# Expert rows added into the residual rows in DRAM by the scattering DMAs

## The edit

The DRAM tensor now holds one row per token (two halves) and 128 rows more. The residual rows are written to it once the first two gathers have landed. Scatters add to it; an empty slot adds to the spare row of its own partition instead of being skipped. Each scatter waits for the one before it. At the end the sums are read back straight into `rows_tok`, and `sum_rows` is gone. Of the zeroing in the first stage, only the spare rows are left.

```diff
-                if c in (20, 24, 28, 32):
-                    r = c - 20
+                if c == 20:
                     sp.wait_ge(pad_r, 4)
-                    sp.dma_start(y_dram.rearrange("(p r) d -> p r d", p=P)[:, r:r + 4, :],
-                                 junk[:, :].unsqueeze(1).to_broadcast([P, 4, HALF])).then_inc(moe["prepared"], 16)
+                    sp.dma_start(y_dram[2 * T:2 * T + P, :], junk[:, :]).then_inc(moe["prepared"], 16)
...
-        y_dram = nc.dram_tensor("expert_rows", (2 * TOP * T, HALF), F32, kind="Internal").ap()
+        y_dram = nc.dram_tensor("token_rows", (2 * T + P, HALF), F32, kind="Internal").ap()
...
             load_gate_up(sp, 2, 2)
+            for b in range(2):
+                sp.wait_ge(gathered[b], 16)
+            sp.dma_start(y_dram[0:2 * T, :].rearrange("(t p h) d -> p t (h d)", p=P, h=2), x1_tok).then_inc(moe["x_rows"], 16)
...
         def load_rows(sp, t):
-            sp.dma_start(y_tok[:, t, :, :].rearrange("p j d -> p (j d)"),
-                         y_dram[2 * TOP * P * t:2 * TOP * P * (t + 1), :].rearrange(
-                             "(p r) d -> p (r d)", r=2 * TOP)).then_inc(y_in[t], 16)
+            sp.dma_start(rows_tok[:, t, :], y_dram[2 * P * t:2 * P * (t + 1), :].rearrange("(p h) d -> p (h d)", h=2)).then_inc(
+                y_in[t], 16)
...
-            link(dve.tensor_scalar(scatter_row[:, :], scatter_row[:, :], 2.0, half, ALU.mult, ALU.add))
+            dve.wait_ge(moe["tables"], 1)
+            link(dve.tensor_scalar(scatter_row[:, :], gather_row[:, :], const[:, K_TOK:K_TOK + 1], float(2 * T), ALU.subtract,
+                                   ALU.min))
+            link(dve.tensor_scalar(scatter_row[:, :], scatter_row[:, :], const[:, K_TOK:K_TOK + 1], None, ALU.add))
...
             dve.sem_inc(moe["drained"], 1)
-            for t in range(TT):
-                sum_rows(dve, t)
-
-        def sum_rows(dve, t):
-            dve.wait_ge(y_in[t], 16)
-            dve.tensor_tensor(rows_tok[:, t, :], y_tok[:, t, 0, :], rows_tok[:, t, :], ALU.add).then_inc(moe["pair"], 1)
-            dve.wait_ge(moe["pair"], 2 * t + 1)
-            dve.tensor_tensor(rows_tok[:, t, :], y_tok[:, t, 1, :], rows_tok[:, t, :], ALU.add).then_inc(moe["pair"], 1)
...
             dve.wait_ge(moe["spread"], t + 1)
-            dve.wait_ge(moe["pair"], 2 * t + 2)
+            dve.wait_ge(y_in[t], 16)
...
-                if not isinstance(n, int) or n >= 2:
+                if isinstance(n, int):
+                    pool.wait_ge(moe["x_rows"], 16)
+                    if n == 1:
+                        pool.wait_ge(scattered[0], 16)
+                else:
                     pool.wait_ge(scattered[b], (n - b) * 8)
+                    pool.wait_ge(scattered[1 - b], (n + b) * 8)
...
                 pool.indirect_dma_start(y_dram[:, :], bass.IndirectOffsetOnAxis(ap=s_cur[b][:, 0:1], axis=0), y_row[b], None,
-                                        bounds_check=2 * TOP * T - 1, oob_is_err=False).then_inc(scattered[b], 16)
+                                        bounds_check=2 * T + P - 1, compute_op=ALU.add).then_inc(scattered[b], 16)
```

More of the change, by code:

```diff
@@ L263, in program @@
         xg = [ar1[:, 24576 + b * 512:24576 + b * 512 + 512] for b in range(2)]
-        y_tok = hx_[:, :].rearrange("p (t j d) -> p t j d", t=TT, j=TOP)
         hot_of = [stat_mean[:, :], stat_std[:, :]]
@@ L953, in act_block1 @@
                 if t == 0:
-                    act.wait_ge(moe["prepared"], 64)
+                    act.wait_ge(moe["prepared"], 16)
                 act.activation(junk[:, :], x1_tok[:, t, 0:HALF], ACT.Square, accum_out=stat(R_A, t)).then_inc(rsq_r, 1)
@@ L1143, in program @@
             "h_tok", "h_dram", "scale", "exp_in", "exp", "onehot", "rank", "pos", "table",
-            "tables", "x_t", "x", "gu", "act", "prod", "h_t", "h", "y", "pass", "done", "begun", "sums", "drained", "pair", "prepared", "hot", "spread", "gu_half")}
+            "tables", "x_t", "x", "gu", "act", "prod", "h_t", "h", "y", "pass", "done", "begun", "sums", "drained", "x_rows", "prepared", "hot", "spread", "gu_half")}
         gathered = [sem(f"moe_gathered{b}") for b in range(2)]
@@ L1722, in scatter @@
                 pool.indirect_dma_start(y_dram[:, :], bass.IndirectOffsetOnAxis(ap=s_cur[b][:, 0:1], axis=0), y_row[b], None,
-                                        bounds_check=2 * TOP * T - 1, oob_is_err=False).then_inc(scattered[b], 16)
-            pool.wait_ge(moe["prepared"], 64)
+                                        bounds_check=2 * T + P - 1, compute_op=ALU.add).then_inc(scattered[b], 16)
+            pool.wait_ge(moe["prepared"], 16)
             pool.wait_ge(idx_r, 1)
@@ L1747, in pool_moe @@
             pool.sem_inc(moe["done"], 1)
-            pool.wait_ge(moe["prepared"], 80)
+            pool.wait_ge(moe["prepared"], 32)
             for b in range(2):
```

## The program it belongs to

```python
# first block, after the two branches
x = x + (g_a * y_a + g_b * y_b) @ w_out + b_out
h = rms_norm(x, norm_ffn_g)
x = x + hierarchical_moe(h, ...)     # 32 experts, 2 per token
x = rms_norm(x, norm_final_g)
# second block
x = x + 0.5 * swiglu(rmsnorm(x, g_ffn1), w1_gate, w1_up, w1_down)
...

# the mixture, for token t with its two chosen experts e and weights w_e
out[t] = sum over e of w_e * ((silu(h[t] @ w_gate[e]) * (h[t] @ w_up[e])) @ w_down[e])
```

## Where the time went without the edit

| | |
|---|---|
| median of 3 runs | 2006.96 us (2005.65 to 2008.64) |
| profiled execution | 2007.4 us, span 2005.5 us |
| granted TensorE clock, mean | 0.994 |
| PE, DVE, ACT, POOL busy | 96%, 47%, 27%, 10% |
| HBM read, written | 348.29 MB, 19.40 MB |
| software (GpSimd) DMA queue | 5680 packets, 8.03 MB |

### Its profile

How to read it: one execution, slowest core, us unless ns; L and a number is a source line. 1 busy time by engine, 2 the same in 40 slices (tenths; PEclk the granted TensorE clock), 3 DMA queues, 4 the chain that set the end, 5 groups by cost and what they waited for, 6 DMA issues and landing times.

```text
span 2005.5 us, 24664 instructions
## 1 busy us (share of the span) xinstructions
PE 1925.7 (96%) x8895; PEld 1347.4 (67%) x8896; DVE 941.4 (47%) x1464; ACT 545.8 (27%) x835; POOL 196.0 (10%) x236
## 2 busy tenths in 40 slices
PE   7999999999997899998999999999999999999998
PEld 6888887885332233333788888886656688888886
DVE  4998983434111111113644443346796444454423
ACT  4234435331000000000522222233337642222222
POOL 2000000001111112111000000001237300000000
PEclk9999999999999999999999999999999999999999
DMA  6444232287999999999333332334110033333332
GB/s 201 153 139 126 84 99 91 79 361 301 424 426 426 427 427 396 417 427 379 105 95 94 99 99 95 92 93 112 55 58 7 12 95 94 94 94 106 102 95 74
DMA packets 153190, 358.70 MB, mean 179 GB/s; under 512 B 31756, under 2 KB 89537, under 8 KB 127898
## 3 DMA queue, kind: packets, MB, share of 16 engines
q1 hardware_dynamic: 147418, 349.64, 47.7%
q0 software_dynamic: 5680, 8.03, 1.1%
q10 hardware_dynamic: 16, 0.00, 0.0%
HBM read 348.29 MB, written 19.40 MB: 183 GB/s over the span
## 4 chain that ended last, share of the span: by engine, by line
PE 78%; SPq 8%; DVE 5%; DMA 4%; ACT 2%; issue 2%; POOL 1%; ACTq 0%; DVEq 0%
PE psum L508 15%; PE psum L510 15%; PE psum L509 15%; PE psum L1343 7%; SPq L1209 6%; PE psum L649 5%; PE psum L650 5%; PE psum L651 5%; PE psum L1353 4%; DMA expert_down_third<-in_w_expert_down_dram 2%; DMA arena<-in_w_expert_down_dram 2%; PE psum L2130 1%; PE psum L386 1%; PE psum L2163 1%; DVE arena L2485 1%
## 5 line engine op out<-in xcount | busy, mean ns | idle before, releaser
L503 DVE TENSOR_TENSOR w_lo<-w_raw,w_hi 128x1024 fp32r<-128x1024 f32 (+1 forms) x232 | 284.8, 1228 | 573.5 <-ACT w_hi L498 573.4
L508 PE MATMUL psum<-h_hi,w_hi 128*128 128x512 f32 x1240 | 487.9, 393 | 2.9 <-DVE w_lo L503 1.1
L510 PE MATMUL psum<-h_hi,w_lo 128*128 128x512 f32 x1240 | 483.1, 390 | 0.0
L509 PE MATMUL psum<-h_lo,w_hi 128*128 128x512 f32 x1240 | 483.0, 389 | 0.0
L498 ACT ACTIVATE w_hi<-w_raw 128x1024 fp32r<-128x1024 f32 (+1 forms) x232 | 245.0, 1056 | 864.7 <-PE psum L510 647.0
L508 PEld LDWEIGHTS psum<-h_hi,w_hi 128*128 128x128 f32 x1240 | 233.0, 188 | 55.6 <-issue 5.2
L509 PEld LDWEIGHTS psum<-h_lo,w_hi 128*128 128x128 f32 x1240 | 233.0, 188 | 49.2 <-issue 1.7
L510 PEld LDWEIGHTS psum<-h_hi,w_lo 128*128 128x128 f32 x1240 | 232.8, 188 | 48.6
L1343 PE MATMUL psum<-arena,w_raw 128*64 128x512 f32 x800 | 181.7, 597 | 13.4 <-DMA arena<-in_w_expert_up_dram 12.6
L1006 DVE SCALAR_TENSOR_TENSOR arena<-arena,vec 128x512 f32<-128x512 f32 x240 | 162.5, 746 | 1.0 <-ACT arena L834 1.0
L1478 ACT ACTIVATE w_raw<-psum 128x256 f32<-128x256 f32 x36 | 13.8, 383 | 462.0 <-PE psum L1343 462.0
(11 more groups left out here) (338 smaller groups left out, 2052.2 us busy)
## 6 DMA issues: line engine op xcount, KB each, us to landing
arena<-in_w_expert_gate_dram SPq DMA_DIRECT2D x44, 1024.0 KB, 23.2
arena<-in_w_expert_up_dram SPq DMA_DIRECT2D x44, 1024.0 KB, 26.3
arena<-in_w_expert_down_dram SPq DMA_DIRECT2D x22, 2048.0 KB, 28.9
w_raw<-in_w_in_dram SPq DMA_DIRECT2D x44, 512.0 KB, 3.7
w_raw<-in_w_gate_dram SPq DMA_DIRECT2D x88, 256.0 KB, 2.8
w_raw<-in_w_up_dram SPq DMA_DIRECT2D x88, 256.0 KB, 3.0
w_raw<-in_w_down_dram SPq DMA_DIRECT2D x44, 512.0 KB, 3.6
expert_down_third<-in_w_expert_down_dram SPq DMA_DIRECT2D x10, 2048.0 KB, 27.8
```

Source lines behind the costliest of these rows:

```text
L503: eng.tensor_tensor(wlo[:, s, :, 0:n], raw[:, slot, :, 0:n], whi[:, s, :, 0:n].bitcast(F32), ALU.subtract).then_inc(w_lo, 1)
L508: eng.matmul(o, w_h, x_h, start=first, stop=False)
L509: eng.matmul(o, w_h, x_l, start=False, stop=False)
L510: return eng.matmul(o, w_l, x_h, start=False, stop=last)
```

## Forecast, written ahead of the run

Weight transfer was taken to bind the expert stage, so added DMA work is paid almost in full: 5 + 11.5 + 21 - 4 = about +33 us, less a few for dips: +30, 2037 us; range 2016 to 2065 us.

## Timing with the edit

Change in run time: +1.4%.

| | before | after |
|---|---|---|
| median | 2007.8 us (4 runs, 2005.65 to 2008.96) | 2036.47 us (4 runs, 2033.03 to 2036.9) |
| ratio to before, 95% interval | | 1.0141 [1.0129, 1.0153] |
| profiled execution, span | 2007.4 us, 2005.5 us | 2033.03 us, 2031.2 us |
| HBM read, written | 348.29, 19.40 MB | 346.19, 17.56 MB |
| software DMA queue | 5680 packets, 8.03 MB | 7856 packets, 13.12 MB |

What follows compares the result with a forecast made beforehand.

Steps and rivals of the forecast that it cites:

- the read of the destination: Expert stage: an adding scatter must also read its destination; if engines pay as for any transfer, 8.9 MB, 21 us.
- A price by DMA: Rival for adding with empty slots skipped: each adding scatter holds engines about 1 us longer; time within 4 us of 2036.
- The empty rows: Expert stage: every scatter now writes all 128 rows, 8.9 MB, 4.9 MB more than before, adding 11.5 us.
- The residual rows written to DRAM: Expert stage: 2.1 MB written, issued once the weight stream is saturated, adding 5 us.
- The serial order of the scatters: Expert stage: costs nothing unless a landing, 6.4 us, grows beyond the 13 to 15 us of a pass.
- The tail: After the last weights: read-back halves, eight VectorE sums vanish, next weights come earlier; last sums start about 4 us sooner.
- such dips: Expert stage: dips in the weight stream have room for added work, a few us off, from about +33 to +30.

## Afterwards

### Why the prediction was right

**The main cause.** The weights of the experts pass through the same 16 DMA engines as the scatters, and these engines are full for nearly the whole stage. The change makes each scatter dearer to them in two ways: it adds, and it sends the rows of empty slots too. With both taken back, and everything else of the change kept, the kernel took 2006.4 us, the same as before (2007.5 us). With all rows written but not added it took 2012.5 us, and with the adding as well 2036.5 us. So 6.1 us are the bytes of the empty rows and 24.0 us are the adding. The adding alone is most of the 28.7 us that the change cost. In the other order: adding the filled rows alone costs 14.4 us, and adding the empty ones too 15.7 us. Skipping the empty slots would have given back more than half of the loss.

**What the adding costs the engines.** The prediction took the read of the destination as a transfer like any other: 8.9 MB at 427 GB/s, 21 us. The software queue's own time grew by 25.8 us (59.4 against 33.6 us for the same 13.12 MB), and the run by 24.0 us. The profile counts no bytes for these reads. The rates bear them out. DMA view, over the expert stage of the kernel that overwrites all rows (475.1 to 925.1 us) and of the kernel after (473.6 to 947.1 us):

```profile
DMA packets 29798, 190.81 MB, mean 424 GB/s; under 512 B 4600, under 2 KB 4600, under 8 KB 8352
```

```profile
DMA packets 31917, 191.09 MB, mean 404 GB/s; under 512 B 4572, under 2 KB 4572, under 8 KB 10436
```

With the reads of the 33 adding scatters in that stretch, 33 x 0.262 = 8.65 MB, the second is (191.09 + 8.65) MB / 473.5 us = 422 GB/s, about the rate of the first. That the engines truly read the destination at this price is the reading that fits; only the total was measured. A price by DMA does not fit: with the empty rows skipped, as many scatters add, and the queue's time falls by 25.3 us (34.1 against 59.4 us). The Trainium skill, "DMA: Bandwidth & Descriptors", section "Issuing engines are not separate DMA queues", says that DMAs started by different engines all run on the same 16 DMA engines and interleave. This trace agrees: while GpSimd's scatters added, the rate of the stage, nearly all of it SyncE's weights, was about 400 GB/s in place of 425.

**The empty rows.** The prediction gave their writes 11.5 us, from 4.9 MB. The queue moved 5.09 MB more and took 12.1 us more engine time, so the size was right. By the medians it was 6.1 us on the path, by the stage of the two profiled executions 7.3 us (450.0 against 442.7 us), since the weight stream had room. DMA view of the expert stage, kernel that skips and overwrites (474.2 to 916.9 us), then the one that writes all rows:

```profile
GB/s 383 425 424 420 424 426 426 426 427 425 427 427 425 426 427 425 426 427 428 425 426 429 426 426 426 427 426 416 412 308 388 427 425 427 427 425 427 427 426 425
```

```profile
GB/s 382 426 421 425 424 427 426 426 424 427 427 428 425 426 427 428 427 425 426 428 424 430 425 428 427 425 428 425 429 406 401 425 426 426 428 426 425 429 426 425
```

The dip in the 28th to 31st slice, where SyncE waits up to 16.4 us for TensorE to free a weight slot, is almost gone in the second: that much of the added work cost nothing, about 3.5 us by the rates. The prediction took off 3 us for such dips.

**The residual rows written to DRAM.** Predicted at 5 us, because the stream was thought to be saturated when they are issued. It was not yet: in the kernel after they were issued at 472.8 us and had landed at 480.4 us, and the stage's next weights were issued only at 477.3 us. The first 11 us of the stage moved 219 GB/s in the kernel before, and 383 GB/s in the kernel that skips and overwrites, with this store. The stage grew by 1.1 us with the store and the serial order in it. This term was too large by about 4 us; the adding, 3 us above its 21 us, made up for most of that. The stage began 0.7 to 2.2 us earlier in the four new kernels, which the prediction did not have, and which made them faster still. That is no more than the spread of runs of one kernel (3.6 us over 16 runs of the kernel before), so it may be chance; whether the missing zeroing in the first stage does it was not tried alone.

**The serial order of the scatters.** Predicted at nothing unless a landing outlasts a pass. A landing grew from 6.4 to 9.1 us, below the 13 to 15 us of a pass. GpSimd first waits for the earlier scatter's landing, then for the rows that VectorE has weighted. The view of the scatter's index tile in the kernel after (what GpSimd's idle time ended with: us in all, times):

```profile
  DMA token_rows<-w_raw,scatter_now: 186.7, 33
  DVE w_raw L1649: 158.5, 34
```

Before each of the 34 scatters it still waited for VectorE's rows, after the earlier scatter had landed, so the order delayed none of them.

**The tail.** Predicted 4 us shorter, measured 3.7 us: the next layer's weights queue behind 2.1 instead of 4.2 MB, and eight sums of VectorE are gone. Before, the sums ended at 949.7 us and the weights came into use at 949.9 us, so that either alone would have held the end nearly as long; no run removes only one. The last sums began 4.4 us after the first spreading matmul, 8.2 us before.

**The sum.** Predicted +30 us, measured +28.7 us by the medians and +25.7 us by the two profiled executions. The mechanism held, and the largest term, the adding, was nearly right (21 for 24.0 us). Two terms were too large on the path, the empty rows' writes (11.5 for 6.1 us) and the store (5 for 1 us), together by over 9 us. The 3 us taken off for dips and the 3 us missing from the adding covered most of that. That the total came within 2 us is in part luck.

**Open.** The adding of the filled rows alone, with the empty ones skipped, lengthened the stage by 15.9 us (458.6 against 442.7). The queue's time grew by 12.6 us there, and the destination bytes, 3.8 MB at 427 GB/s, give 9 us. The DMA views of the two stages (packets, MB, share of the 16 engines), first with overwriting, then with adding, show where the rest lies:

```profile
q1 hardware_dynamic: 24384, 178.24, 95.7%
q0 software_dynamic: 5440, 7.77, 4.7%
```

```profile
q1 hardware_dynamic: 24623, 180.01, 93.7%
q0 software_dynamic: 7552, 7.78, 7.1%
```

GpSimd's queue took 11.8 us more in the stage (7.1% of 458.6 us against 4.7% of 442.7 us). SyncE's queue moved 1.8 MB more before the last down matmuls of the stream began, 4 us at 427 GB/s, and as much less after them (96.78 against 98.54 MB). Together these are the 15.9 us. Why this stage ended at a later point of the weight stream the runs do not show, and it also has a longer dip, 399, 383, 318, 371 and 397 GB/s in five slices. The queue's 12 us for 9 us of bytes are in about the same proportion as its 25.8 us for 21 us in the kernel after; why an added row costs more than its bytes stays open too.

### What to carry to other kernels

An accumulating scatter saves a pass over the data later, but the DMA engines pay for the add itself, here a quarter more than for a second transfer of the same rows (25.8 us of engine time against 21). So ask first whether the engines have time where the scatters run, and not how much the end is shortened: here 3.7 us of tail were bought with 32 us in a stage bound by weight loads. Never send padding rows through it if an index out of bounds can skip them; and before a small store is charged in full, look for dips in the rate just where it is issued.

### What the runs showed of the hardware beyond this

- An adding scatter keeps GpSimd's issue for 1.59 us in place of 1.02 us and makes 64 packets more (7856 - 5680 = 2176 = 34 x 64), with or without empty rows.
- The HBM bytes of the page are the same (346.19 MB read, 17.56 MB written) in all four new kernels, though two skip 5.1 MB of rows and two read their destination. Skipping shows in the bytes of the software queue; the read of a destination shows in no count of bytes, only in time.
- The clock of TensorE fell now here, now there. The down matmuls behind the last weights took 5.35 us in the kernel after, where they took 3.65 us before. The granted clock there, in the windows view of the kernel after, was 0.69, and it had been at 1.00 in the 7 us ahead:

```profile
940.00:947.00 7.00, 4.33 (x20) 1.62 (x20) 1.44 (x3) 0.38 (x1) 1.19 (x2) 1.00 1.04 384
947.00:952.50 5.50, 5.35 (x16) 1.46 (x16) 0.00 (x0) 0.00 (x0) 0.06 (x1) 0.69 1.01 425
```

This cost nothing: the loop behind them began 6.3 us after their start in both kernels (953.36 and 923.77 us). In the kernel that skips and overwrites, the loop itself ran at 0.72, behind the same matmuls (3.65 us) and the same gap (2.7 us) as in the kernel before, where it ran at 1.00. What decides between the two is not shown.
